# Reordering the opening of a hybrid decoder layer: decay projections, constants and loads

### What is the reference?

```python
u = rmsnorm(h, norm_mix_w[l])
proj = u @ w_in[l]
hq, hf, hi, hg, att = jnp.split(proj, [...], axis=-1)
f = lb + (1.0 - lb) * jax.nn.sigmoid(hf)          # decay, from the lower bound lb
log_f = jnp.log(f)
k_hg = 1.0 - f
o_hg = hgrn2_chunkwise(q_hg, k_hg, v_hg, log_f)   # recurrent heads
o_hg = rmsnorm(o_hg, hg_norm_w[l]) * jax.nn.silu(hg)
o_att = sliding_window_attention_with_sinks(aq, ak, av, sinks[l])
h = h + jnp.concatenate([o_hg, o_att], axis=-1) @ w_out[l]
v = rmsnorm(h, norm_ffn_w[l])
gate = causal_depthwise_conv(v @ w_gate[l], conv_w[l], conv_b[l])
h = h + (jax.nn.silu(gate) * (v @ w_up[l])) @ w_down[l]
return rmsnorm(h, final_norm_w)
```

### What was edited?

The orders of the opening change on every engine but SyncE, whose loads change in their waits. On TensorE all four decay groups come first; the two added ones are given the PSUM banks 5 and 7. The constants are loaded after the first two sub-tiles of x, not ahead of all, and what ScalarE and VectorE compute from them stands at a token Y, behind the first norms and transposes. The load of sub-tile 4 of x (the next tile's first) waits until the first weight tile has landed. The squares of the first four norms write to space in PT, so that these wait for no buffer of normed x. Value groups wait for each of their two weight tiles on its own. GpSimd asks for weight tiles 2 and 3 (gates) one decay group earlier.

```diff
 FIRST = {
     "pe": """
-T-4 T-3 T-2 T-1 f0 f1 v0 v1 q0 q1 f2 T0 T1 v2 f3 v3 j0 j1 j2 ak q2 j3 g0 g1 T2 g2 T3 g3 av q3
+T-4 T-3 T-2 T-1 f0 f1 f2 f3 v0 v1 q0 q1 v2 T0 v3 T1 j0 j1 j2 ak q2 j3 g0 g1 T2 g2 T3 g3 av q3
 """,
     "act": """
-n-4 n-3 n-2 n-1 T-4 T-2 f0 f1 v0 v1 n0 n1 e0 e1 f2 v2 f3 v3 T0 e2 j0 j1 j2 T1 n2 ak n3 fx e3 j3 g0
+n-4 n-3 n-2 n-1 T-4 T-2 Y f0 f1 n0 e0 f2 v0 e1 v1 n1 f3 v2 T0 v3 e2 j0 j1 j2 T1 n2 ak n3 fx e3 j3 g0
 g1 T2 g2 T3 g3
 """,
     "dve": """
-c-4 c-3 c-2 c-1 T-3 T-1 b0 b1 c0 c1 q0 q1 b2 b3 fx q2 c2 c3 q3 av
+c-4 c-3 c-2 c-1 T-3 T-1 Y b0 b1 c0 b2 q0 q1 c1 b3 fx q2 c2 c3 q3 av
 """,
     "pool": """
-L0 L1 L8 L9 L6 L7 L4 L5 L10 b0 b1 b2 L2 L3 b3 O0 O1 O2 O3
+L0 L1 L8 L9 L6 L7 L4 L5 L10 b0 b1 L2 L3 b2 b3 O0 O1 O2 O3
 """,
...
+        if kind == "f" and key[0] == 0 and key[1] >= 2:
+            return [((BANK_H1, BANK_O)[key[1] - 2], (end,) + key)]
...
-    dense = 0
+    dense = 2
...
-        if piece[0] in DENSE:
+        if piece[0] in DENSE and piece[:3] not in (("f", 0, 2), ("f", 0, 3)):
             dense += 1
...
+        squares = PT[:, 0, 0:2, :].rearrange("p a b -> p (a b)")
...
                     line.wait_ge(*turned(0, t, s))
-                    line.wait_ge(s_wi[8], 16)
-                    line.wait_ge(s_wi[9], 16)
                     bank_wait(piece)
                     for kc in range(KC):
+                        line.wait_ge(s_wi[8 + kc // 4], 16)
...
-                    if slot_free(i):
+                    if i >= 4:
                         line.wait_ge(*slot_free(i))
...
-                        act(out=ubf[i % 2][:], in_=norm_in(*key)[:], func=AF.Square, scale=D ** -0.5, accum_out=ssq).then_inc(sems["sqr"], 1)
+                        act(out=ubf[i % 2][:] if i >= 4 else squares, in_=norm_in(*key)[:], func=AF.Square, scale=D ** -0.5, accum_out=ssq).then_inc(sems["sqr"], 1)
...
                     i = turn[("na",) + key]
+                    if 2 <= i < 4:
+                        line.wait_ge(*slot_free(i))
...
-            eng.dma_start(out=cst[:], in_=cst_d).then_inc(setup["cst"], 16)
             for piece in plan["sp"]:
...
+                    if n == 4:
+                        line.wait_ge(s_wi[0], 16)
...
+                    elif n == 1:
+                        eng.dma_start(out=cst[:], in_=cst_d).then_inc(setup["cst"], 16)
```

More of the change, by code:

```diff
@@ L253, in piece_of @@
         return ("wb", kind[1], n)
+    if kind == "Y":
+        return ("consts",)
     if kind == "P":
@@ L766, in scalar_program @@
             act = eng.activation
[L767 to L772, removed]
+            line.wait_ge(setup["pool"], 1)
+            act(out=stat[:, 63:64], in_=zero[:, 0:1], func=AF.Exp)
             for piece in plan["act"]:
                 kind, key = piece[0], piece[1:]
-                if kind in ("na", "final"):
+                if kind == "consts":
+                    line.wait_ge(setup["dve"], 1)
+                    act(out=tmp4, in_=tmp4, func=AF.Exp).then_inc(setup["act"], 1)
+                    line.wait_ge(setup["dve"], 4)
+                    act(out=lnoml, in_=oml, func=AF.Ln)
+                    line.wait_ge(setup["cst"], 16)
+                    act(out=esink, in_=cst[:, C_SINK:C_SINK + 8], func=AF.Exp).then_inc(setup["act"], 1)
+                elif kind in ("na", "final"):
                     i = turn[piece]
                     ssq, rstd = stat[:, 4 * (i % 16):4 * (i % 16) + 1], stat[:, 4 * (i % 16) + 1:4 * (i % 16) + 2]
-                    if slot_free(i):
+                    if i >= 4:
                         line.wait_ge(*slot_free(i))
@@ L907, in vector_program @@
             tt, stt = eng.tensor_tensor, eng.scalar_tensor_tensor
[L908 to L916, removed]
             line.wait_ge(setup["pool"], 8)
@@ L919, in vector_program @@
                 kind, key = piece[0], piece[1:]
-                if kind == "nc":
+                if kind == "consts":
+                    line.wait_ge(setup["cst"], 16)
+                    tt(out=tmp4, in0=cst[:, C_LBL + 4:C_LBL + 8], in1=cst[:, C_LBL:C_LBL + 4], op=ALU.subtract).then_inc(setup["dve"], 1)
+                    line.wait_ge(setup["act"], 1)
+                    eng.tensor_scalar_add(out=lb, in0=tmp4, scalar1=1.0).then_inc(setup["dve"], 1)
+                    line.wait_ge(setup["dve"], 2)
+                    eng.reciprocal(out=lb, in_=lb).then_inc(setup["dve"], 1)
+                    line.wait_ge(setup["dve"], 3)
+                    tt(out=oml, in0=tmp4, in1=lb, op=ALU.mult).then_inc(setup["dve"], 1)
+                    eng.tensor_scalar_mul(out=bq8, in0=cst[:, C_BQ:C_BQ + 4], scalar1=0.125).then_inc(setup["dve"], 1)
+                elif kind == "nc":
                     k, t, s = key
                     i = turn[("na",) + key]
+                    if 2 <= i < 4:
+                        line.wait_ge(*slot_free(i))
                     line.wait_ge(setup["nw%d" % k], 16)
```

### What did one profiled run look like?

One profiled execution on the slowest core, in us unless ns is written; L12 is line 12 of the kernel. 1 busy time (PEld: TensorE's weight loads), 2 busy tenths in 40 slices (PEclk: granted clock), 3 DMA queues, 4 the chain that ended last, 5 costly groups with the idle time before them and its releaser, 6 DMA issues.

```text
span 1452.4 us, 25315 instructions; the slowest of 8 cores (1446.1 to 1452.4 us)
## 1 busy us (share of the span) xinstructions
PE 1410.9 (97%) x7709; PEld 668.2 (46%) x7858; DVE 805.3 (55%) x1230; ACT 662.9 (46%) x1204; POOL 612.3 (42%) x979
## 2 busy tenths in 40 slices
PE   3999999999999999999999999999999999999998
PEld 1545455455454544444444444444444444444443
DVE  3376655756557475536635645745644644654652
ACT  3887777777778675223313313413322323322322
POOL 3274554736546465425415414514424423422430
PEclk9999999999999999999999999999999999999999
DMA  9987677686765896760050051041033024023002
GB/s 187 195 153 186 138 183 154 157 172 140 187 146 153 155 191 172 227 193 15 1 174 30 1 159 44 2 129 60 15 95 95 15 59 131 15 59 102 30 1 87
DMA packets 127476, 160.11 MB, mean 110 GB/s; under 512 B 93808, under 2 KB 93936, under 8 KB 127344
## 3 DMA queue, kind: packets, MB, share of 16 engines
q1 hardware_dynamic: 117824, 124.40, 31.4%
q0 software_dynamic: 9520, 34.08, 13.0%
HBM read 128.05 MB, written 42.47 MB: 117 GB/s over the span
## 4 chain that ended last, share of the span: by engine, by line
PE 95%; DMA 2%; issue 1%; DVE 1%; POOL 0%; ACT 0%; SPq 0%; DVEq 0%; POOLq 0%; ACTq 0%
PE ps L750 41%; PE ps L760 21%; PE ps L629 15%; PE ps L739 7%; PE ps L660 4%; PE ps L711 1%; DMA wi<-w_in 1%; PE ps L721 1%; PE ps L650 1%; PE ps L639 1%; DMA xr<-x 1%; PE ps L681 1%; PE ps L693 1%; DMA wg<-w_gate_cast 1%; PE ps L700 0%
## 5 line engine op out<-in xcount | busy, mean ns | idle before, releaser
L750 PE MATMUL ps<-uT,wg 128*128 128x512 bf16 x1380 | 315.9, 380 | 4.4 <-DMA wg<-w_gate_cast 2.6
L750 PE MATMUL ps<-uT,wu 128*128 128x512 bf16 x1378 | 315.3, 379 | 1.5
L760 PE MATMUL ps<-wd,actT 128*128 128x512 bf16 x1380 | 305.0, 379 | 1.5
L629 PE MATMUL ps<-uT,wi 128*128 128x512 bf16 x998 | 233.9, 382 | 3.4 <-DMA wi<-w_in 1.6
L750 PEld LDWEIGHTS ps<-uT,wg 128*128 128x128 bf16 x1408 | 137.2, 98 | 169.3 <-issue 5.3
L760 PEld LDWEIGHTS ps<-wd,actT 128*128 128x128 bf16 x1408 | 137.4, 98 | 166.5
L750 PEld LDWEIGHTS ps<-uT,wu 128*128 128x128 bf16 x1408 | 137.0, 98 | 165.9 <-issue 0.9
L1145 POOL TENSOR_SCALAR R<-R,csts 128x512 f32<-128x512 f32 x176 | 163.5, 929 | 86.8 <-ACT R L902 86.0
L1024 DVE TENSOR_TENSOR actT<-ps,R 128x512 bf16<-128x512 f32 x176 | 120.3, 688 | 139.5 <-PE ps L750 104.0
L896 ACT ACTIVATE R<-ps 128x512 f32<-128x512 f32 x176 | 104.1, 592 | 203.6 <-DVE R L1014 147.8
L902 ACT ACTIVATE R<-R 128x512 f32<-128x512 f32 x176 | 108.9, 627 | 187.1 <-DVE R L1014 148.3
(11 more groups left out here) (123 smaller groups left out, 1528.0 us busy)
## 6 DMA issues: line engine op xcount, KB each, us to landing
xr<-x SPq DMA_DIRECT2D x34, 512.0 KB, 5.0
h_mid<-xr SPq DMA_DIRECT2D x32, 512.0 KB, 4.5
xa<-h_mid SPq DMA_DIRECT2D x32, 512.0 KB, 5.1
xr<-h_mid SPq DMA_DIRECT2D x32, 512.0 KB, 3.9
out<-xr SPq DMA_DIRECT2D x32, 512.0 KB, 2.7
xa<-x SPq DMA_DIRECT2D x30, 512.0 KB, 4.7
wi<-w_in POOLq DMA_DIRECT2D x11, 512.0 KB, 16.8
w_down_cast<-w_down POOLq DMA_DIRECT2D x10, 512.0 KB, 6.8
```

The source lines that it names most:

```text
L629: ins = mm(ps[bank[piece][0]][:, 0:T], lhsT=wt[:, kc, m * P:(m + 1) * P], rhs=uT[t % 2][:, kc, :], start=(kc == 0), stop=(kc == KC - 1))
L750: ins = mm(ps[bank[piece][0]][:, 0:T], lhsT=wbt[w][:, kc, m * P:(m + 1) * P], rhs=vT[:, kc, :], start=(kc == 0), stop=(kc == KC - 1))
L760: ins = mm(ps[bank[piece][0]][:, 0:512], lhsT=actT[:, c, s * P:(s + 1) * P], rhs=wbt[w][:, c % 4, :], start=(c == 0), stop=(c == NFC - 1))
```

### How long did it take before?

| | before |
|---|---|
| median of 3 runs | 1455.36 us (1455.01 to 1456.04) |
| profiled execution's own time | 1453.96 us |
| its span, slowest core (cores 1446.1 to 1452.4) | 1452.4 us |
| TensorE busy | 1410.9 us, 97% |
| ScalarE busy | 662.9 us, 46% |
| VectorE busy | 805.3 us, 55% |
| GpSimd busy | 612.3 us, 42% |
| share of the chain that ended last on TensorE | 95% |

### What was expected?

The prediction took TensorE to wait for weights in the opening and to be close to full afterwards. 3.5 + 2.0 + 0.9 - 0.5 - 1.2 = 4.7 us off 1455.4 gave 1450.7 us, range 1448.0 to 1454.2.

### What happened to the run time?

Run time stayed within half a per cent, up by 0.19%.

The changed kernel takes 1458.51 us, the kernel before 1455.31 us (medians of 22 runs each). The ratio is 1.0019, with a 95% interval of 1.0013 to 1.0026. Ratios here leave out runs in which one die was disturbed. The forecast was 1450.7 us (range 1448.0 to 1454.2), faster.

The account below looks back on a forecast made before the run.

Parts of the forecast that it names:

- Two more decay groups fill TensorE's wait for the value weights: Opening, wait before the second value tile at 32.78 us: 16 decay matmuls at 0.22 leave the later stretch, 3.5 us gained.
- The 0.5 us that I had put for later waits: After the value groups, TensorE reaches the next weights earlier and waits about 0.5 us, counted against the gain.
- The clock stays up: Value matmuls in the opening: TensorE idles about half as long, so 14 matmuls take 0.22 us, not 0.36: 2.0 us gained.
- Half a value group runs ahead: Opening, before the second value tile lands: four value matmuls at 0.22 us run early, 0.9 us gained.
- Holding back x brings the first weights about 2 us sooner, the second value tile no sooner: Start of the opening, DMA queues: first weights some 2 us sooner, second value tile no sooner, so nothing gained directly.
- ScalarE will not follow all of the advance: From 57 to 75 us: ScalarE, busy 16.43 of 18 us, will not follow all of the advance, 1.2 us lost.
- The other side, named with 1456.5 us: First tile's attention: late x and constants make TensorE wait all it gained plus 1 us; slower by over 0.2% given 0.05.
- What is gained stays gained: After the opening TensorE is close to full, so time gained should stay gained unless another engine takes it back.

### Why was the prediction wrong?

The main cause of the slower time is one wait that the forecast's sum did not have: on every core TensorE stands still for 3.4 to 4.8 us near 61 us, ahead of the third gate group, and then runs the next eight matmuls at about half its clock, where before there was no wait. With only the late x load moved ahead of a key transpose in SyncE's queue, that wait was gone on every core, and the kernel took 0.9991 of the time before (0.9982 to 1.0001), against 1.0019 (1.0013 to 1.0026) for the change as it is.

Three things make the loss, and a run was made for each. First, the load of the next tile's fourth sub-tile of x takes 18.0 us instead of 9.3. With the decay groups first, the first key transpose is issued at 35.2 us instead of 43.3, ahead of that load in the same queue, and it breaks into packets under 512 B; with the weights' queue never empty, the queues take turns (400 and 396 packets in 9 us), and most of SyncE's turns are spent on small packets. Moving the load ahead of the transpose brought it down to about 10 us with every byte still there; taking two weight tiles out of its way, with the transpose still ahead of it, to 11.1 to 13.1 us. Second, ScalarE works in order, and an eviction that TensorE needs stood behind the norm that waits for this x. With just that norm moved behind the eviction, and the load as late as ever, the first state matmul came at 70.0 us instead of 73.1. Third, and apart from this wait, holding x back until the first weights are there makes the later loads later: the DMA engines moved 1.19 MB from 14 to 22 us with the weights' queue nearly alone, 1.54 MB with both at work. Without the hold the lead at the attention keys was 5.1 us instead of 2.9, and the ratio fell to 1.0001 (0.9991 to 1.0011), with the wait at the gate groups still there.

The steps of the forecast, one by one:

- *Two more decay groups fill TensorE's wait for the value weights, 3.5 us.* Right in mechanism: all 32 decay matmuls ran from 19.6 to 29.3 us. But TensorE consumes a weight tile in 16 matmuls, about 3.5 us, and the queue brings one in about the same time (3.3 to 3.7 us, from 1.45 MB in 9 us and 1.14 MB in 8 us), so the waits moved on: up to the attention keys TensorE waited 5.1 us in the slowest core's trace (2.5 and 1.7 us for weights, 0.9 us for an eviction; on most cores the third wait too is for weights), against 4.6 us for the value weights before. The 0.5 us that I had put for later waits was mis-sized: on this core they took 2.6 us.
- *The clock stays up, 2.0 us.* Right where it was placed, on six cores of eight: the granted clock in the stretch from 33 to 45 us rose from 0.82 to 1.00 in the slowest core's trace, and two cores still fell to 0.66 and 0.74 from 33 to 38 us. The forecast did not see that it would fall again: behind the wait at 61 us it was 0.54 from 66 to 70 us on the slowest core. From the third gate group to the attention values took 6.28 us for 3.90 before, 2.4 us lost.
- *Half a value group runs ahead, 0.9 us.* As said: four matmuls at 29.3 us.
- *Holding back x brings the first weights about 2 us sooner, the second value tile no sooner.* The first weights came 3.1 us sooner (19.0 for 22.1, each on its slowest core). The second value tile came later, 31.7 us for 31.0 on the mean core, so a step put at nothing had a cost, about 2 us of the lead. I read full engines as a fixed rate; they were full in both cases, and moved less with one queue.
- *ScalarE will not follow all of the advance, 1.2 us.* This is the step that failed most. I took ScalarE for busy (16.43 of 18 us) and guessed a backlog. It was idle instead, 6.1 to 7.1 us, waiting for a load whose landing I had not followed, and TensorE behind it. The cost was the whole lead of 2.9 us at 50 us and 3.4 us more.
- *The other side, named with 1456.5 us: late x delays the next norms until TensorE waits for all it gained and 1 us more.* This came about, in the gate groups rather than in attention, and larger; the half clock behind the wait, 2.4 us, was not in it.
- *What is gained stays gained.* It holds for what is lost, from the first state matmul on: 3.4 us behind there, 3.9 us at the second pass, 3.2 us at the end.

With the load moved ahead the change is worth about 1.5 us at the end of the opening (68.2 us for 69.7), a third of the 4.7 us forecast. The hold was still in that kernel; without the hold and with the load moved ahead was not run together, so what the change can be worth stays open. Open too is the rest of what holding x back costs. That fewer bytes move while only weights are loading fits the longer time that a byte of a casting load takes (estimated below). But from 10 to 31 us SyncE's queue moved the same with the hold and without (1.67 and 1.70 MB, mean of eight cores), and the weights' queue 2.21 MB against 2.54; no run shows why.

### What carries over to other kernels?

When a change fills a wait for a DMA, find the next thing that has to come through the same engines, and ask when it is issued, what stands before it in its own queue, and which engine works in order behind it; the wait moves there. Put a large, urgent load ahead of a transpose with many small packets while another queue is full: here that was 10 us for 18. Before an operation that waits for a load goes into a fixed order, put the evictions ahead of it that free banks for the bottleneck. And before a load is held back to favour another, look at what is due when it comes after all.

### What did the runs show of the hardware?

- With two queues at work, the DMA engines took turns by packet and not by byte: 400 and 396 packets carried 1.45 and 0.15 MB in 9 us, and on all eight cores of the changed kernel the two counts from 43 to 52 us were within 1% of each other. A 512 KB load behind a transpose took 18 us, ahead of it about 10 us.
- "Busy" DMA engines are no fixed rate. From 14 to 22 us, mean of eight cores, they moved 1.19 MB at 98% busy with casting loads nearly alone, and 1.54 MB at 103% with plain loads beside them and no hold. In the second case the casting loads took 81% for 0.98 MB and the plain ones 22% for 0.56 MB. That makes an estimate: 0.83 against 0.39 of the share per MB, so a byte of a casting load (counted as bf16) held an engine about twice as long.
- The granted clock did not follow from the length of one wait. Ahead of the value groups of the changed kernel, six cores waited 1.4 to 2.5 us and kept a granted clock of 1.00 from 33 to 38 us; two waited 3.5 and 3.9 us and had 0.66 and 0.74. But with the x load moved ahead, one core waited 2.0 us before the attention keys and ran their eight matmuls in 3.56 us at half clock, and another waited 2.8 us and ran them in 1.89 us. The wait of 4.2 us at the third gate group cost its own length and another 2.4 us.
